# Hybrid S5 / RG-LRU / MoE block: scan blocks every 6 products, gate loads on ScalarE's queue, S5 results read inside the scan's block

## The edit

The scan blocks follow every 6 products in place of 7, their output matmuls 4 products after their start in place of 5, their transposes 5 in place of 6. The gate tiles `gb` are loaded by ScalarE's queue, each ahead of the split of a weight tile; the wait for the store that frees the tile's slot moves to ScalarE with it. The reads of the S5 results of the first two quarters are issued by SyncE in the scan's block at the iteration of product 30, into the half of `h_hi` and `h_lo` that the third quarter has left, after waits for that quarter's products and for the S5 stores. `mix_and_route` issues only the reads of quarters 2 and 3.

```diff
-        HEAD, PERIOD, OUT, TURN = 2, 7, 5, 6
+        HEAD, PERIOD, OUT, TURN = 2, 6, 4, 5
...
             def _(sp):
...
-                def load_gate(m):
...
-                load_gate(0)
-                load_gate(1)
                 load_in(0)
                 load_u(0)
                 load_table(0)
                 load_out(0)
                 load_y(1)
                 for m in range(UNITS):
-                    load_gate(m + 2)
                     ring.load(sp, first_block + m + 2 * ring.SLOTS)
...
                     if m % DB == 0 and 2 <= m // DB + 1 < QUARTERS:
                         load_y(m // DB + 1)
+                    if m == UNITS - 2:
+                        sp.wait_ge(ring.made, first_block + DB * 3)
+                        for s in sent:
+                            sp.wait_ge(s, 32 * CBS)
+                        for tq in range(2):
+                            for a in range(2):
+                                sp.dma_start(hold["ys"][a][:, tq].bitcast(F32), d["ys_t"][a, :, tq * Q:(tq + 1) * Q].rearrange("(k p) t -> p k t", p=P)
+                                             ).then_inc(hold["ys_in"][tq], 16)
                 store_b(UNITS - 1)
-                for s in sent:
-                    sp.wait_ge(s, 32 * CBS)
                 sp.wait_ge(b_sent, 16 * UNITS)
...
             def _(act):
...
+                def load_gate(m):
+                    if m >= UNITS:
+                        return
+                    slot, blk, tq = m % SLOTS, m % DB, m // DB
+                    if m >= SLOTS:
+                        act.wait_ge(b_sent, 16 * (m - SLOTS + 1))
+                    act.dma_start(gb[:, slot, :], d["gb_t"][blk * P:(blk + 1) * P, tq * Q:(tq + 1) * Q]).then_inc(gb_in[slot], 16)
+
+                load_gate(0)
+                load_gate(1)
                 for m in range(UNITS):
+                    load_gate(m + 2)
                     ring.split_high(act, first_block + m + ring.SLOTS)
...
 # mix_and_route
-        ys = [h[:, 0].rearrange("p (s k) t -> p s k t", s=2) for h in both]
+        ys, ys_in = hold["ys"], hold["ys_in"]
...
-                load_s(0)
                 for n in range(SLOTS):
                     load_gate(n)
                 for p, (kind, n) in enumerate(slots):
                     if kind == MIX:
                         ring.load(sp, first_block + n + 2 * ring.SLOTS)
-                        if n == 2:
-                            load_s(1)
                         if n % DB == 0 and 2 <= n // DB + 1 < QUARTERS:
                             load_s(n // DB + 1)
                         load_gate(n + SLOTS)
```

More of the change, by code:

```diff
@@ L1298, in mix_and_route @@
         pair = lambda n: [sem(n + "0"), sem(n + "1")]
-        ys_in, g_in, x_in, x2_sent, h2_sent = (pair(n) for n in ("ys_in", "g_in", "x_in", "x2_sent", "h2_sent"))
+        g_in, x_in, x2_sent, h2_sent = (pair(n) for n in ("g_in", "x_in", "x2_sent", "h2_sent"))
         RAW = 4
@@ L2228, in hybrid_block @@
             hold["yl_in"] = [early.enter_context(nc.semaphore(f"yl_in{i}")) for i in range(2)]
+            hold["ys"] = [hold[n][:, 0].rearrange("p (s k) t -> p s k t", s=2) for n in ("h_hi", "h_lo")]
+            hold["ys_in"] = [early.enter_context(nc.semaphore(f"ys_in{i}")) for i in range(2)]
             front(nc, d, ident, ring, hold)
```

## What the kernel has to compute

```python
h = rms_norm(x, norm_mix)
proj = h @ w_in                    # -> u_s5 | x_lru | g_lru | gate_a | gate_b
y_s5 = s5_mixer(u_s5, ...)         # diagonal complex state space model
z = gelu(y_s5) @ w_s5_out
y_a = z[..., :d] * sigmoid(z[..., d:])
y_lru = rglru_mixer(x_lru, ...) * gelu(g_lru)
y_b = y_lru @ w_lru_out
x = x + (sigmoid(gate_a) * y_a + sigmoid(gate_b) * y_b) @ w_o
x = x + hierarchical_moe(rms_norm(x, norm_ffn), ...)   # top 2 of 8 experts in the best of 4 groups
out = rms_norm(x, norm_final)      # 2048 tokens, width 1024, float32
```

## Where the time went without the edit

| what | value |
|---|---|
| time, median of 3 runs | 2749.65 us (2744.98 to 2753.09) |
| profiled execution: its own time, span | 2743.75 us, 2742.0 us |
| PE / DVE / ACT busy, share of the span | 88% / 60% / 44% |
| first and last product matmul of `scan_and_project` | 933.6 us, 1215.3 us |
| first product matmul of `mix_and_route` | 1242.3 us |

### Profiler output for the unedited kernel

How to read it: one execution, slowest core, us unless ns; L and a number is a source line. 1 busy time by engine, 2 the same in 40 slices (tenths; PEclk the granted TensorE clock), 3 DMA queues, 4 the chain that set the end, 5 groups by cost and what they waited for, 6 DMA issues and landing times. The chain is left out here.

```text
span 2742.0 us, 33301 instructions
## 1 busy us (share of the span) xinstructions
PE 2425.7 (88%) x11014; PEld 1966.3 (72%) x11015; DVE 1632.9 (60%) x1870; ACT 1193.7 (44%) x1284; POOL 374.4 (14%) x588
## 2 busy tenths in 40 slices
PE   7999999999999789867999993999999899998830
PEld 6788787878788667756888882788887677786630
DVE  5679668676856356546345335554446766557756
ACT  4566565645555322213112212444445656456632
POOL 3043315230500000000000001000000000100024
PEclk8999999999999899988999995999999999999975
DMA  7585666756464889967455425664668977779759
GB/s 130 149 213 161 185 189 199 217 164 177 141 178 139 261 218 274 279 186 225 150 184 185 134 77 192 223 244 154 243 217 318 323 262 263 292 274 327 289 199 365
DMA packets 476276, 589.73 MB, mean 215 GB/s; under 512 B 50832, under 2 KB 314000, under 8 KB 474640
## 3 DMA queue, kind: packets, MB, share of 16 engines
q1 hardware_dynamic: 430208, 425.93, 51.0%
q10 hardware_dynamic: 33712, 119.71, 11.1%
q0 software_dynamic: 12256, 42.80, 4.8%
HBM read 452.96 MB, written 135.41 MB: 215 GB/s over the span
## 5 line engine op out<-in xcount | busy, mean ns | idle before, releaser
L74 PE MATMUL a_ps<-h_hi,ring_hi 128*128 128x512 f32 x1152 | 457.1, 397 | 11.3 <-DVE ring_lo L124 9.1
L76 PE MATMUL a_ps<-h_hi,ring_lo 128*128 128x512 f32 x1152 | 452.0, 392 | 0.0
L75 PE MATMUL a_ps<-h_lo,ring_hi 128*128 128x512 f32 x1152 | 451.3, 392 | 0.0
L124 DVE TENSOR_TENSOR ring_lo<-ring_raw,ring_hi 128x1024 fp32r<-128x1024 f32 x208 | 255.1, 1231 | 226.2 <-ACT ring_hi L117 226.0
L2070 DVE TENSOR_TENSOR w_in_lo<-w_in_raw,w_in_hi 128x2048 fp32r<-128x2048 f32 x128 | 287.6, 2289 | 55.8 <-ACT w_in_hi L2000 55.8
L117 ACT CAST ring_hi<-ring_raw 128x1024 fp32r<-128x1024 f32 x208 | 217.1, 1044 | 218.7 <-PE s_ps_b L76 148.8
L74 PEld LDWEIGHTS a_ps<-h_hi,ring_hi 128*128 128x128 f32 x1152 | 218.1, 189 | 63.1 <-DVE ring_lo L124 11.6
L2000 ACT CAST w_in_hi<-w_in_raw 128x2048 fp32r<-128x2048 f32 x128 | 237.5, 1906 | 44.0 <-PEq L1629 27.4
L76 PEld LDWEIGHTS a_ps<-h_hi,ring_lo 128*128 128x128 f32 x1152 | 217.8, 189 | 47.1
L75 PEld LDWEIGHTS a_ps<-h_lo,ring_hi 128*128 128x128 f32 x1152 | 218.4, 190 | 44.9
L74 PE MATMUL e_ps_g<-w_in_hi,e_xt_hi 128*128 (+1 forms) x376 | 157.8, 420 | 52.1 <-DVE w_in_lo L2070 42.9
(11 more groups left out here) (387 smaller groups left out, 4685.7 us busy)
## 6 DMA issues: line engine op xcount, KB each, us to landing
ring_raw<-in_w_in_dram SPq DMA_DIRECT2D x144, 512.0 KB, 4.6
w_in_raw<-in_expert_w_gate_dram SPq DMA_DIRECT2D x32, 2048.0 KB, 8.4
w_in_raw<-in_expert_w_up_dram SPq DMA_DIRECT2D x32, 2048.0 KB, 13.8
w_down_raw<-in_expert_w_down_dram ACTq DMA_DIRECT2D x31, 2048.0 KB, 13.7
y_slots<-e_y ACTq DMA_DIRECT2D x47, 512.0 KB, 4.9
y_slots<-a_none SPq DMA_DIRECT2D x33, 512.0 KB, 6.1
ring_raw<-in_w_lru_out_dram SPq DMA_DIRECT2D x32, 512.0 KB, 5.9
ring_raw<-in_w_s_out_dram SPq DMA_DIRECT2D x32, 512.0 KB, 4.6
```

The costliest lines, as they stand in the source:

```text
L74: nc.tensor.matmul(out, l_hi, r_hi, start=start, stop=False)
L75: nc.tensor.matmul(out, l_hi, r_lo, start=False, stop=False)
L76: return nc.tensor.matmul(out, l_lo, r_hi, start=False, stop=stop)
L124: self.nc.vector.tensor_tensor(self.lo[:, slot, :, :], self.raw[:, slot, :, :], self.hi[:, slot, :, :].bitcast(F32), ALU.subtract).then_in ...
```

## On the chip

The edit cost 1.8% of the run time.

The changed kernel takes 2799.35 us (median of 4 runs, 2798.44 to 2800.78) against 2751.37 us for the kernel before in the same comparison: a ratio of 1.0185, 95% interval 1.0161 to 1.0209. It is 48 us slower; 2735 us had been forecast. Its profiled execution has a span of 2798.3 us, against 2742.0 us.

The account below looks back on a forecast made before the run. Bounds: TensorE nearly always busy and DMA almost full (0.90) in the RG-LRU branch stage, TensorE idle 26.6 us at the seam. Seam gain 13 to 14 us, gates 5, denser traffic minus 4: about 15 us less, 2735 us, range 2721 to 2747.

Parts of the forecast that it names:

- A queue of their own gives the gates 5 us: RG-LRU branch stage: gates no longer stand behind S5 loads; 5 us of TensorE's 15.5 us wait counted back.
- The strongest way to the other side: RG-LRU branch stage: ScalarE, held by store waits, splits weights late; with denser traffic costs 20 us, 2756 us; slower given 0.06.
- Denser S5 traffic costs 4 us: RG-LRU branch stage: S5 traffic packed into 24 products in place of 28, DMA already at 0.90; 4 us lost.
- The seam falls from 26.6 to 13 us: Seam to the mixing stage: early S5 reads cut TensorE's wait to about 12.4 - 2.5 + 3; gain 13 to 14 us.
- 12.4 + 3: Seam: 4.2 MB of reads run 12.4 us at 337 GB/s, plus 3 us in the seam sum.
- the term of 3 us: Seam: the 3 us added in the sum, where the block waits for the branch's last store, issued behind the reads.

## Looking back

### Why the prediction was wrong

**The main cause: a wait moved into an engine's ordered stream closed a loop.** The gate load of a product may go out only when the store of the product four earlier has landed. On SyncE that wait held back only SyncE. On ScalarE it holds back the casts of the weight tiles, and SyncE issues the awaited store only behind a weight load that itself waits for ScalarE's last cast. A short turn of cast, split, weight load, store and landing took 8.46 us, 5.01 of them from the issue of the store to the next gate load, against 5.4 us for a product. Where reads of S5 or RG-LRU tiles stood around the store this step took 8.4 to 11.4 us, and one turn took 21.9 us. ScalarE waited 171.0 us for stores, VectorE 91.5 us for ScalarE, and TensorE 50.9 us for the S5 state, which VectorE makes in order behind those splits. The stage of the RG-LRU branch went from 281.2 to 333.9 us. The wait itself is not new: in the kernel before, SyncE stood ahead of the gate loads for 120.4 us, in 26 pieces, until a store of this branch had landed (waits of SyncE's queue from 930 to 1262 us):

```profile
SPq L1053 <- DMA b_t<-s_gb: 120.4, 26, 8.5
```

There TensorE waited only 15.5 us for VectorE to free a product's buffer. Three runs show the cause from both sides. Putting the gate loads back on SyncE's queue gave 2754.04 us, with the stage at 292.5 us. Moving the gate loads alone made the kernel before 41.8 us slower (ratio 1.0145). The changed kernel with six slots in place of four, so that ScalarE waits for a store two products older, took 2742.48 us (ratio 0.9988, interval 0.9975 to 1.0002), with 22.5 us of that wait left.

One long turn of the changed kernel, ScalarE, then VectorE, shows how it passes on:

```profile
1043.54 1.06 ACT L117 CAST ring_hi<-ring_raw 128x1024 fp32r<-128x1024 f32 x1 [8.22 <-PE s_ps_b L76]
1063.45 0.33 ACTq L1185 DMA_DIRECT2D s_gb<-gb_t  x1
1063.87 1.04 ACT L117 CAST ring_hi<-ring_raw 128x1024 fp32r<-128x1024 f32 x1 [19.27 <-DMA b_t<-s_gb]
```

```profile
1064.95 1.23 DVE L124 TENSOR_TENSOR ring_lo<-ring_raw,ring_hi 128x1024 fp32r<-128x1024 f32 x1 [11.35 <-ACT ring_hi L117]
1066.09 1.22 DVE L1235 TENSOR_TENSOR s_t<-s_tab,s_scanned 128x1024 f32<-128x1024 f32 x1
```

ScalarE sat idle for 19.27 us. VectorE had nothing to wait for but that cast, yet the S5 arithmetic of L1235 stands behind it and started 11 us later than it could have. The store that this turn waited for was issued at 1052.05 us behind 4 MB of reads and took 11.4 us to land. TensorE then waited 20.76 us for the state. So the loop's short turns are not the whole cost: the stores that landed late behind bulk reads, which had held only SyncE before, made TensorE's longest wait. How the loss divides between the two isn't shown.

**The forecast's steps, one by one.**

1. *A queue of their own gives the gates 5 us.* The step failed in its sign: it priced the freed gates and left the wait that travels with them to a side case. The freed part was real: VectorE's 49.7 us of waits for gates are gone, and the changed kernel with six slots was 11.6 us faster than with the gates on SyncE's queue and four slots (2742.48 against 2754.04 us). How much of that the queue gave and how much the slots isn't shown. The Trainium skill (DMA: Bandwidth & Descriptors, Issuing engines are not separate DMA queues) says that DMAs started by several engines run on the same 16 DMA engines and that starting them from several only saves the sequencer's issue time. The traces agree that the issue itself is small, 0.33 us a gate load as a rule; here the 49.7 us lay in the order of one queue, and the price of the move in the wait ahead of the issue.

2. *The strongest way to the other side.* It named this very mechanism, ScalarE held by the wait for the branch's stores, and gave it 20 us and 2756 us with a small chance. Its size was off: 41.8 us alone and 40 to 45 us in the full change (2799.35 against 2754.04 us with the gates put back is 45; each set against the kernel before in its own comparison, 48.0 and 8.1 us slower, it is 40). It also put the harm at the weights, which would be split late. TensorE waited nowhere in this stage for a split weight tile: it waited for the S5 state, which VectorE makes behind the late splits. The turn of the loop could have been added up from the trace before, since cast, split, both issues and the landing of a store (6.1 us in the median) all stand in it; it wasn't.

3. *Denser S5 traffic costs 4 us.* Mis-sized and given to the wrong cause: nothing was put down for the output matmuls, which now come one product sooner after a block's start. The new period with its earlier output and transposes costs 14.2 us alone, and moving only output and transposes one product earlier, at the old period, costs 15.8 us. The output matmuls come before VectorE has made the state: TensorE waited 18.8 us for it in the latter kernel, and not at all in the kernel before. In the changed kernel this tight spot is also where the lateness of the loop comes out, so the wait grows to 50.9 us. Pure density was not measured: period 6 with the old delays cost 27.8 us, but by a collision of the transposes with the next block's start.

4. *The seam falls from 26.6 to 13 us.* The direction was right, the size wrong. With the gates put back on SyncE's queue TensorE waited 20.2 us at the seam; this kernel is 6.1 us faster than the one that has only the new period, and differs from it by the early reads alone. In the full change the seam is 24.5 us, as SyncE's queue after it shows:

```profile
1269.52 0.51 SPq L1089 DMA_DIRECT2D h_hi<-ys_t  x1
1270.07 0.65 SPq L1089 DMA_DIRECT2D h_lo<-ys_t  x1
1270.76 2.17 SPq L1089 DMA_DIRECT2D h_hi<-ys_t  x1
1272.98 1.32 SPq L1089 DMA_DIRECT2D h_lo<-ys_t  x1
1274.35 2.33 SPq L108 DMA_DIRECT2D ring_raw<-in_w_s_out_dram  x1
1276.72 5.61 SPq L1050 DMA_DIRECT2D b_t<-s_gb  x2
1288.90 0.32 SPq L1336 DMA_DIRECT2D m_ga<-ga_t  x1
```

The reads were to start 2.5 us before the last product ended; they start 5 us after its last matmul (1264.2), since the late casts and the loads behind them make SyncE late too. The last store of the branch is issued from 1276.72 on behind 4.2 MB of reads and a weight load, and the next stage begins only at 1288.9. With the gates put back the reads still start 1.4 us behind the last matmul (1221.46 against 1220.1), not 2.5 us ahead of it. And from the first read to the next stage's first matmul 19.2 us go by there and 19.6 us in the changed kernel, where the sum had 12.4 + 3: the first of the two stores behind the reads took 5.20 us to issue with the gates put back and 5.13 us in the changed kernel, and landed 10.6 and 10.7 us after its issue began. That queueing was missing from the term of 3 us. With six slots the reads do start ahead of the end (1215.18 against 1216.1), and the wait is still 18.8 us, but there the last store was also held back until the one before it had landed (1232.42), by a wait that this kernel has besides.

**The sum.** The gates alone 41.8, the period with its delays alone 14.2, the early reads -6.1 us: 49.9 us against 48.0 measured. The parts add up to within 2 us, but that is partly luck, as they aren't independent: TensorE waited 12.4 us for the state in the first of these kernels, 19.7 us in the second and 50.9 us in the full change.

**What stays open.** `mix_and_route` takes 4.4 us longer and the stages behind it 5.1 us longer between these two traces. In both stretches it is PE's busy time that grew (388.6 to 394.5 us, and 898.2 to 903.5 us). The four kernels that changed only `scan_and_project` took 400.7 to 406.3 us and 1105.6 to 1108.2 us for the two stretches, so the growth doesn't need the change of these stages; its cause stays open. Not run either: six slots with the gates on SyncE's queue.

### What to carry to other kernels

Before a load moves to another engine's queue, read what its wait depends on: if the awaited transfer is issued behind work that needs that engine, the move closes a loop, and its turn is the sum of the steps and the landing; compare it with the time of one unit of work. Here two more slots took the loss away, with the load still on the other queue. And when work is scheduled closer, look for the hand-over that had only just been on time: one product less of delay turned a wait of nothing into four waits of 5 us.

### What the runs showed of the hardware that was not expected

A DMA issue can hold SyncE where bulk reads stand ahead of it in its queue: the issue of a store of 256 KB took 0.58 to 0.67 us as a rule, but 5.14 us at 1052.05 us of the changed kernel behind 4 MB of reads, 5.13 us at 1276.72 us, and 5.07 us at the seam of the kernel with six slots. These stores landed 10.7 to 11.4 us after their issue began, against 5.0 us at 1249.09 us. The rows of SyncE's queue, in the changed kernel and at the seam of the one with six slots (the last row spans two stores and the wait for the landing of the first, which that kernel adds between them):

```profile
1041.52 1.22 SPq L1045 DMA_DIRECT2D h_hi<-yl_t  x1
1042.78 1.71 SPq L1045 DMA_DIRECT2D h_lo<-yl_t  x1
1047.25 4.75 SPq L108 DMA_DIRECT2D ring_raw<-in_w_lru_out_dram  x1
1052.05 5.14 SPq L1050 DMA_DIRECT2D b_t<-s_gb  x1
```

```profile
1221.25 11.50 SPq L1052 DMA_DIRECT2D b_t<-s_gb  x2
```

TensorE's granted clock was lower where it had been idle: 0.94 over the stage before, 0.88 after, 0.83 in the stretch from 1040 to 1100 us, while its busy time over the stage stayed within 1 us. With the gate loads alone moved, the clock was 0.89 and the busy time 9.7 us longer.
